# Setup by tiles of x beside the first block, and the last output product by token halves, in a three-layer transformer kernel

**Profiler page.** The page is one execution under the profiler, slowest core; times in us unless marked ns, Lnnn a source line. Parts: engine busy times, 40 slices in busy tenths (PEclk is TensorE's granted clock), DMA queues, the critical chain, the costliest instruction groups (busy, mean ns, idle before and its releaser), DMA issues.

```text
span 2056.6 us, 24806 instructions
## 1 busy us (share of the span) xinstructions
PE 1986.6 (97%) x9623; PEld 1598.5 (78%) x9623; DVE 1047.3 (51%) x1426; ACT 704.7 (34%) x1022; POOL 18.3 (1%) x57
## 2 busy tenths in 40 slices
PE   7999999999999999989999999999999969999998
PEld 5989778888888777668888887766778848888887
DVE  4544555434555454565524556665445575533544
ACT  4344332212243444342212233444433332222232
POOL 0000000000000000000000000000000000000000
PEclk9999999999999999999999999999999989999999
DMA  3421133333333221143243234112323313333322
GB/s 127 115 62 62 56 90 100 90 111 85 87 97 123 94 86 52 37 122 85 84 118 98 79 90 135 55 62 62 108 69 95 103 41 102 92 92 102 89 77 80
DMA packets 301117, 180.75 MB, mean 88 GB/s; under 512 B 19291, under 2 KB 297924, under 8 KB 301036
## 3 DMA queue, kind: packets, MB, share of 16 engines
q1 hardware_dynamic: 291345, 179.03, 29.9%
q10 hardware_dynamic: 9691, 0.63, 0.3%
HBM read 175.80 MB, written 2.75 MB: 87 GB/s over the span
## 4 chain that ended last, share of the span: by engine, by line
PE 90%; DVE 5%; ACT 3%; issue 2%; SPq 0%; DMA 0%; ACTq 0%; DVEq 0%
PE psum L1437 28%; PE psum L1439 27%; PE psum L1438 27%; PE psum L1667 1%; DVE wl L935 1%; PE psum L1619 1%; PE psum L1628 1%; PE psum L1590 1%; PE psum L1641 1%; PE psum L1704 1%; ACT wh L583 1%; PE psum L1678 1%; DVE ss L944 1%; PE psum L1557 1%; PE psum L1686 0%
## 5 line engine op out<-in xcount | busy, mean ns | idle before, releaser
L935 DVE TENSOR_TENSOR wl<-stage,wh 128x2048 fp32r<-128x2048 f32 (+3 forms) x182 | 367.5, 2020 | 131.7 <-ACT wh L583 130.9
L583 ACT CAST wh<-stage 128x2048 fp32r<-128x2048 f32 (+3 forms) x182 | 307.0, 1687 | 230.4 <-PE psum L1439 217.0
L1437 PE MATMUL psum<-x2l,wh 128*128 128x512 f32 x768 | 304.8, 397 | 12.0 <-DVE wl L935 12.0
L1437 PE MATMUL psum<-xl,wh 128*128 128x512 f32 x736 | 300.8, 409 | 10.2 <-DVE xl L950 10.1
L1439 PE MATMUL psum<-x2h,wh 128*128 128x512 f32 x768 | 301.0, 392 | 0.0
L1438 PE MATMUL psum<-x2h,wl 128*128 128x512 f32 x768 | 300.9, 392 | 0.0
L1439 PE MATMUL psum<-xh,wh 128*128 128x512 f32 x736 | 288.4, 392 | 0.0
L1438 PE MATMUL psum<-xh,wl 128*128 128x512 f32 x736 | 288.1, 391 | 0.0
L1437 PE MATMUL psum<-hidl,wh 128*128 128x512 f32 x528 | 205.7, 390 | 2.6 <-DVE wl L935 2.6
L1438 PE MATMUL psum<-hidh,wl 128*128 128x512 f32 x528 | 205.4, 389 | 0.0
L1439 PE MATMUL psum<-hidh,wh 128*128 128x512 f32 x528 | 205.4, 389 | 0.0
(11 more groups left out here) (268 smaller groups left out, 2508.0 us busy)
## 6 DMA issues: line engine op xcount, KB each, us to landing
stage<-in_ffn_w_gate_dram SPq DMA_DIRECT2D x44, 512.0 KB, 4.0
stage<-in_ffn_w_up_dram SPq DMA_DIRECT2D x44, 512.0 KB, 5.2
stage<-in_w_in_dram SPq DMA_DIRECT2D x40, 512.0 KB, 4.1
stage<-in_a_w_in_dram SPq DMA_DIRECT2D x24, 512.0 KB, 4.8
stage<-in_ffn_w_down_dram SPq DMA_DIRECT2D x32, 384.0 KB, 4.1
stage<-in_w_gate_dram SPq DMA_DIRECT2D x22, 512.0 KB, 4.0
stage<-in_w_up_dram SPq DMA_DIRECT2D x22, 512.0 KB, 5.3
stage<-in_ffn_w_down_dram SPq DMA_DIRECT2D x32, 320.0 KB, 3.7
```

Source lines behind the costliest of these rows:

```text
L583: nc.scalar.copy(wh[:, par, 0:n], stage[:, par, 0:n]).then_inc(w_hi, 1)
L935: vec.tensor_tensor(wl[:, par, 0:n], stage[:, par, 0:n], wh[:, par, 0:n].bitcast(F32), ALU.subtract).then_inc(w_lo, 1)
L1437: mm(out, a_hi, b_lo, start=start, stop=False)
```

**Old kernel.**

| | before |
|---|---|
| time, median of 3 | 2057.65 us |
| profiled execution | 2058.3 us, span 2056.6 us |
| mean granted TensorE clock | 0.988 |
| TensorE busy | 1986.6 us (97%) |
| TensorE weight loads | 1598.5 us (78%) |
| VectorE busy | 1047.3 us (51%) |
| ScalarE busy | 704.7 us (34%) |
| DMA, mean | 88 GB/s |

**Reference program.**

```python
def first_block(x, ...):
    h = x
    for l in range(DEPTH):
        hn = rmsnorm(h, norm_mix_g[l])
        if l < N_A_LAYERS:
            h = h + mlstm_mixer(hn, a_w_in[l], a_b_gate[l], a_g_head[l], a_w_out[l])
        else:
            h = h + chunked_relpos_attention(hn, b_w_q[j], b_rel_bias[j], b_w_o[j], k_sh, v_sh)
        h = h + swiglu(rmsnorm(h, norm_ffn_g[l]), ffn_w_gate[l], ffn_w_up[l], ffn_w_down[l])
    return rmsnorm(h, final_norm_g)

# second_block, one layer
h = rmsnorm_2(x, pre_mix_w[l])
proj = h @ w_in[l]
...
merged = g_a * (y_a @ w_branch_a[l]) + g_b * (y_b @ w_branch_b[l])
x = x + rmsnorm_2(merged @ w_out[l], post_mix_w[l])
h = rmsnorm_2(x, pre_ffn_w[l])
f = (jax.nn.silu(h @ w_gate[l]) * (h @ w_up[l])) @ w_down[l]
x = x + rmsnorm_2(f, post_ffn_w[l])
```

**Modification.** Setup. x is waited for tile by tile, the first five feature tiles are transposed as they come, each into a bank of its own, and the products of A_q0 and of the gate run for feature tile k as soon as its low part is there; the transposes of tiles 5 to 7 stand between them. The first two of eight slices of A_q0's weights are split ahead of the rest. The squares of x are summed over the features in token layout with an accumulator, their root and reciprocal are spread by a diagonal matrix and a product with ones, and the vectors of gains load through the ScalarE queue.

C_out and up20. The four C_out blocks run on tokens 0 to 255, then on 256 to 511; blocks 1 and 3 keep their split weights in memory of their own (w1h, w1l, w3h, w3l), so that all four are at hand for the second half. While the second half is multiplied, the first half goes through its norm, residual, split and squares, interleaved on VectorE with two weight splits. The first two up20 blocks also run by halves: both on half 0, then both on half 1. Sums over partitions are made by halves between the products.

```diff
+        HALF = [slice(0, S // 2), slice(S // 2, S)]
+        cout, up20 = st["C_out"].b0, st["up20"].b0
+        OUT_W = [(wh[:, 0], wl[:, 0]), (w1h, w1l), (wh[:, 1], wl[:, 1]), (w3h, w3l)]
+        OUT_ORDER = (0, 1, 2, 3, 0, 2, 1, 3)
 # ScalarE
+            def mixer_out():
...
+                    for a in range(2):
+                        t, q = 2 * OUT_ORDER[h] + a, 2 * h + a
...
+                        last = nc.scalar.activation(mixed[:, t, half], src, ACT.Identity,
+                                                    scale=gains[:, POSTMIX + t:POSTMIX + t + 1])
...
+                        nc.scalar.activation(work[:, q % 4, 0:S // 2], src, ACT.Square).then_inc(cs_sq, 1)
 # VectorE
+                split_out(2)
+                halves(0)
+                split_out(3)
+                vec.memset(ssx[:, :], 0.0).then_inc(xp_zero, 1)
+                for h in range(1, 4):
+                    halves(h)
+                dve.wait_ge(fin_res, DT)
+                mixer_rs(0)
+                tiles(0, 0, 2)
+                halves(4)
+                tiles(0, 2, 4)
+                split(up20, 0, SLOT)
+                halves(5)
+                tiles(0, 4, 7)
+                split(up20 + 1, 1, SLOT)
+                halves(6)
+                tiles(0, 7, 10)
+                halves(7)
+                mixer_rs(1)
+                tiles(1, 0, 10)
+                ffn_rs(0)
+                split(up20 + 2, 0, SLOT)
+                ffn_rs(1)
+                vec.memset(ss[:, :], 0.0).then_inc(ss_zero, 1)
+                dve.wait_ge(xp_rs, 2)
+                epilogue("up20", up20, 0, 0)
 # TensorE, C_out and up20
+                for h in range(8):
...
+                    if h == 0:
+                        for k in range(DT):
+                            for a in range(2):
+                                last = half_product(h, a, (k,))
+                    else:
+                        half_product(h, 0)
+                        if h == 4:
+                            pe.wait_ge(cs_add, 8)
+                            mm(psum[:, 4, HALF[0]], ones[:, :], ss[:, HALF[0]], start=True, stop=True).then_inc(pm_sum, 1)
+                        last = half_product(h, 1)
...
+                for b in range(2):
+                    pe.wait_ge(w_lo, up20 + b + 1)
+                    pe.wait_ge(cs_sq, 14 + 2 * b)
+                    half_up(b, 0, 0)
+                    if b == 0:
+                        pe.wait_ge(cs_add, 16)
+                        mm(psum[:, 5, HALF[1]], ones[:, :], ss[:, HALF[1]], start=True, stop=True).then_inc(pm_sum, 1)
+                    else:
+                        pe.wait_ge(xp_add, 8)
+                        mm(psum[:, 6, HALF[0]], ones[:, :], ssx[:, HALF[0]], start=True, stop=True).then_inc(xp_sum, 1)
+                    half_up(b, 0, 1)
+                for k in range(DT):
+                    for a in range(2):
+                        last = half_up(0, 1, a, (k,))
+                last.then_inc(mm_done, 1)
+                half_up(1, 1, 0, range(2))
+                pe.wait_ge(xp_add, 16)
+                mm(psum[:, 7, HALF[1]], ones[:, :], ssx[:, HALF[1]], start=True, stop=True).then_inc(xp_sum, 1)
+                half_up(1, 1, 0, range(2, DT))
+                half_up(1, 1, 1).then_inc(mm_done, 1)
 # TensorE, setup
-                multiply("A_q0", 0, 0, True)
-                norm_total(0)
+                for k in range(DT):
+                    if k >= 1 and k + 5 < DT:
+                        tile_turn(k + 5)
+                    pe.wait_ge(n_lo, k + 1)
+                    if k == 0:
+                        pe.wait_ge(q0_lo, 1)
+                    if k == 2:
+                        pe.wait_ge(w_lo, 1)
+                    for a in range(2):
+                        c = k * 256 + a * P
+                        last = three(psum[:, a, :], wh[:, 0, c:c + P], wl[:, 0, c:c + P], xh[:, k, :], xl[:, k, :],
+                                     k == 0, k == DT - 1)
...
+                    last = three(psum[0:16, 7, :], wgh[:, k, :], wgl[:, k, :], xh[:, k, :], xl[:, k, :],
+                                 k == 0, k == DT - 1)
...
+                pe.wait_ge(x_diag, 1)
+                for t in range(TT):
+                    last = mm(psum[:, 4, t * P:(t + 1) * P], ones[:, :], dg[:, t, :], start=True, stop=True)
+                last.then_inc(x_rs, 1)
                 multiply("A_k0", 1, 1, False)
-                turn_rs(0)
...
-            pe.wait_ge(x_in, 16 * TT)
-            for k in range(DT):
...
+            for t in range(TT):
+                pe.wait_ge(x_in[t], 16)
+                for k in range(5):
+                    last = nc.tensor.transpose(psum[:, 2 + k, t * P:(t + 1) * P], xin[:, t, k * P:(k + 1) * P],
+                                               ident[:, :])
```

More of the change, by code:

```diff
@@ L512, in _ @@
             sp.wait_ge(tab_out, 16)
-            for name in list(st)[2:]:
+            for name in list(st)[3:]:
                 if name == "A_o0":
@@ L598, in outputs @@
                     tile = {"C_out": mixed, "down21": acc}.get(name, res)[:, bass.ds(t, 1), :]
-                    act.wait_ge(ss_added, t + 8 * EVENT[name] - (3 if two else 1))
+                    used = t + 8 * EVENT[name] - (3 if two else 1)
+                    if not isinstance(used, int) or used > 0:
+                        act.wait_ge(ss_added, used)
                     if name == "down11" and (not isinstance(t, int) or t >= 2):
@@ L660, in linear @@
                 last = s.blocks // 2 - 1
-                if last:
+                if begun:
+                    finish(0, 1)
+                elif last:
                     step(0, 0)
@@ L819, in feed_forward, with split_out, halves, mixer_root @@
                 linear(f"down{f}1")
+            def split_out(b):
+                act.wait_ge(w_loaded[b % 2], ((cout + b) // 2 + 1) * 32 + merges_before(st["C_out"], 0) * 16)
+                if b != 1:
+                    act.wait_ge(mm_done, cout)
+                nc.scalar.copy(OUT_W[b][0][:, 0:SLOT], stage[:, b % 2, 0:SLOT]).then_inc(w_hi, 1)
+            def mixer_out():
+                merges = merges_before(st["C_out"], 0)
+                def halves(h):
+                    if h < 4:
+                        act.wait_ge(cs_done, h + 1)
+                    else:
+                        act.wait_ge(mm_done, cout + h - 3)
+                    for a in range(2):
+                        t, q = 2 * OUT_ORDER[h] + a, 2 * h + a
+                        half = HALF[h // 4]
+                        src = psum[:, 2 * (h % 2) + a, 0:S // 2]
+                        last = nc.scalar.activation(mixed[:, t, half], src, ACT.Identity,
+                                                    scale=gains[:, POSTMIX + t:POSTMIX + t + 1])
+                        if h == 7 and a == 1:
+                            last.then_inc(block_out, 4)
+                        if q >= 4:
+                            act.wait_ge(cs_add, q - 3)
+                        nc.scalar.activation(work[:, q % 4, 0:S // 2], src, ACT.Square).then_inc(cs_sq, 1)
+                def mixer_root(h):
+                    act.wait_ge(pm_sum, h + 1)
+                    nc.scalar.activation(rsm[:, HALF[h]], psum[:, 4 + h, HALF[h]], ACT.Sqrt, bias=eps[:, 0:1]
+                                         ).then_inc(pm_root, 1)
+                def ffn_root(h):
+                    act.wait_ge(xp_sum, h + 1)
+                    nc.scalar.activation(rs[:, HALF[h]], psum[:, 6 + h, HALF[h]], ACT.Sqrt, bias=eps[:, 0:1]
+                                         ).then_inc(xp_root, 1)
+                def tiles(h, t0, t1):
+                    for t in range(t0, t1):
+                        y = 8 * h + t
+                        act.wait_ge(xp_res, y + 1)
+                        nc.scalar.activation(xh[:, t, HALF[h]], res[:, t, HALF[h]], ACT.Identity,
+                                             scale=gains[:, PREFFN + t:PREFFN + t + 1]).then_inc(xp_hi, 1)
+                        if y >= 4:
+                            act.wait_ge(xp_add, y - 3)
+                        nc.scalar.activation(work[:, t % 4, S // 2:S], res[:, t, HALF[h]], ACT.Square).then_inc(xp_sq, 1)
+                def split_ahead(b):
+                    act.wait_ge(w_loaded[b % 2], ((up20 + b) // 2 + 1) * 32 + merges * 16)
+                    act.wait_ge(mm_done, cout + b + 1)
+                    nc.scalar.copy(wh[:, b % 2, 0:SLOT], stage[:, b % 2, 0:SLOT]).then_inc(w_hi, 1)
+                split_out(2)
[3 more added lines that the diff above has]
+                    halves(h)
+                mixer_root(0)
+                halves(4)
+                tiles(0, 0, 2)
+                split_ahead(0)
+                halves(5)
+                tiles(0, 2, 5)
+                split_ahead(1)
+                halves(6)
+                tiles(0, 5, 8)
+                halves(7)
+                mixer_root(1)
+                tiles(1, 0, 8)
+                ffn_root(0)
```

(183 more changed lines are left out.)

193 lines of the change are left out of this document (116 added, 77 removed).

**Estimate beforehand.** Outside a few seams TensorE was taken to bound the kernel; gains of 9 us and 0.6 us in the setup and 13 us from C_out to up20, about 23 us together, gave 2034.5 us, in 8 of 10 cases 2028 to 2042 us.

**After the run.** Change in run time: -1.3%.

| | before | after |
|---|---|---|
| time, median | 2057.68 us (2056.06 to 2058.41) | 2029.91 us (2029.56 to 2031.41) |
| ratio | | 0.9868, 95% interval 0.9850 to 0.9885 |
| profiled execution / span | 2058.3 / 2056.6 us | 2029.76 / 2028.0 us |
| TensorE busy | 1986.6 us (97%) | 1980.8 us (98%) |
| TensorE mean granted clock | 0.988 | 0.992 |

What follows compares the result with a forecast made beforehand.

Steps and rivals of the forecast that it cites:

- a first product at about 12 us: Setup: products may start at about 12 us, once one tile of x is copied, scaled and split; before, 30.39 us.
- the second weight block at about 33 us: Setup: the next block after the first products and new sums starts at about 33 us, which removes 9 us.
- 0.6 us for transposes that disappear: Setup: the transposes of rs are no longer needed, a further gain of 0.6 us.
- 1.5 us put down for a low clock at the start: Setup: a slow TensorE clock during the first products costs perhaps 1.5 us.
- 26.7 us of waits, norms and low clock: C_out to up20: 24.8 us of norms and waits plus 1.9 us of clock tail, mostly hidden by token halves.
- 3.8 us: C_out to up20: 576 products of 256 columns come every 0.120 us, not 0.113, a cost of 3.8 us.
- 1.7 us for four half sums: C_out to up20: sums made by token halves cost 1.7 us.
- 8 us of new waits: C_out to up20: last merged tile 1, tiles 6 and 7 2, second half's norm 4, first up block's epilogue 1 us.
- 13 us: C_out to up20: the net gain left after the costs of halves and new waits, 13 us.
- 2 us on tiles 6 and 7 of the first half: C_out to up20: VectorE is late with these two tiles, a new wait of 2 us.
- 4 us on the second half's norm: C_out to up20: TensorE waits for the norm of the second token half, a new wait of 4 us.
- The strongest way to the other side: VectorE falls behind in the seam, weight loads queued behind x hold the setup: about 2062 us; chance of slower 0.02.

**Why the prediction was right in its direction and range, and which term was off.**

**The cause.** Each of the two gains is TensorE working during a stretch in which it used to wait for ScalarE and VectorE, or to run at the lower clock behind such a wait. The kernel became 27.8 us faster (2057.7 to 2029.9 us). With the setup alone it took 2047.2 us, so by the runs the setup gives 9.9 us and the pass from C_out to up20 (the seam) 17.3 us; by the traces of the two kernels it is 9.9 us and 17.7 us. In the seam TensorE's waits fell from 18.3 us to 2.9 us, and the granted clock from C_out's last product on rose from 0.82 to 1.00.

**The setup, right in mechanism, with two small terms that nearly cancel.** Forecast was a first product at about 12 us, the second weight block at about 33 us instead of 42.1 us, a gain of 9 us, plus 0.6 us for transposes that disappear. The trace has 12.28 us and 32.38 us, and the second block is 9.7 us earlier. The third block is 9.9 us earlier, so the transposes that disappeared gave 0.2 us and not 0.6 us: two small products took their place between the two blocks. The 1.5 us put down for a low clock at the start are there: the first eight products take 1.6 us more than at the later pace of 0.23 us, most of them 0.43 us apart; the granted clock of 12.2 to 15.6 us is 0.50, the 1.2 GHz level. With the products held back until all of x was split, the kernel took 2041.5 us, 11.5 us more, which is the whole gain of the setup and a little beyond. This cause is shown.

**The pass from C_out to up20, right in mechanism, a term mis-sized.** The forecast took 26.7 us of waits, norms and low clock, subtracted 3.8 us since products of 256 columns come every 0.120 us, 1.7 us for four half sums and 8 us of new waits, and got 13 us. The first three terms hold. The 288 products of 512 columns before, 0.227 us each, leave 26.7 us of the seam's 92.1 us. In the trace after, 256-column products are 0.12 us apart, and the seam takes 74.35 us, of which 576 x 0.120 = 69.1 us are products; 1.7 us of sums and the waits below leave 0.6 us. The step that failed is the 8 us of new waits: there are 2.9 us (0.82 us for the last merged tile, 0.52 us for the sum of the second half, 1.54 us for the epilogue of the first up20 block). The forecast had put 2 us on tiles 6 and 7 of the first half and 4 us on the second half's norm. Two things were missed. VectorE handles a half tile in 1.40 us and starts the second half's scaling at 1649.8 us; and TensorE reaches that half only after 11.5 us of up20 products on half 0, themselves pushed back by 1.3 us of earlier waits and by the half sums. With 5.8 us of those products taken away (the first block finished before the second begins) the kernel took 2034.2 us, 4.3 us more: only then does the second half's norm lie open. In place of 13 us the seam gave 17.3 us by the runs.

**How the seam's gain divides.** With C_out multiplied block by block, the halves, instructions and memory the same, nothing of the first half's norm can run beside C_out, and the kernel took 2040.0 us, 10.1 us more. The traces say where the time lies; each row is one execution:

| kernel | median of its runs | first C_out product | C_out to third up20 block | last down product to end |
|---|---|---|---|---|
| before | 2057.7 us | 1606.58 | 92.1 us | 14.7 us |
| changed | 2029.9 us | 1595.63 | 74.35 us | 14.7 us |
| new setup alone | 2047.2 us | 1596.16 | 91.8 us | 12.8 us |
| C_out block by block | 2040.0 us | 1595.56 | 86.5 us | 13.4 us |
| first up20 block finished first | 2034.2 us | 1597.14 | 78.4 us | 12.8 us |
| setup's products held back | 2041.5 us | 1607.18 | 74.4 us | 14.5 us |

So the first half's norm running beside the second half's C_out products gives 10.1 us by the runs and 12.2 us by this stretch. The rest, 7.2 us by the runs and 5.6 us by the stretch, remains without that overlap. It belongs to the package of half-length steps (a reciprocal of 256 columns takes 1.75 us, one of 512 took 3.35 us), gains and squares taken straight from PSUM, and up20 products beginning on half 0; the first up20 product follows C_out's last by 6.2 us instead of 12.4 us. Which of the three carries how much was not tried, and stays open. The last column is the same code in every kernel and differs by up to 1.9 us from one execution to another, so a difference of up to 2 us between the times of whole executions says little by itself.

**What the prediction did not have.** 1.1 us of the span's difference lie in stretches that the change left alone. Most of it is in the first feed-forward part. TensorE's waits for split weights there are 6.6 us in all before and 6.5 us after, but the granted clock of a stretch of 10 us about its start was 0.66 before and 0.83 after, and its first down product is 10.8 us earlier where its first up product was 9.8 us earlier. From the one to the other it took 135.8 us in the kernel before and in the one with the setup's products held back, and 134.8 to 135.2 us in the four whose first feed-forward part starts 9 to 10 us earlier. These are single executions, but all six sort by how early this part starts. So this 1 us comes with the setup's gain, and it is part of why holding the products back cost more than 9.9 us; what in the timing sets that clock stays open.

**The strongest way to the other side** was VectorE falling behind with twice as many instructions, at about 2062 us. It did not happen: there are twice as many instructions in the seam, and each takes a little over half the time from start to start.

**What to carry to other kernels.**

Where a chain of norm and split lies between two products that need all of the first, cut it along a dimension that neither reduces over (here the tokens), and put the other half's products over it; then lay out both engines' queues on one clock, and check the order of the products after it too: moving 5.8 us of filler cost 4.3 us. When sizing what remains, let delays that come early push the later deadlines out as well, instead of adding each wait as if TensorE had not waited before. In this setup the gain lay in starting the first product on the first tile: faster preparation by itself (all of x split 3.8 us earlier, the products still held until then) gave nothing.

**What the runs showed of the hardware that was not expected.**

- Cutting VectorE's work in halves cost it little. One add of 128x256 takes 0.42 us by its duration, more than half of the 0.68 us of 128x512, but in a queue of ready instructions halves start 0.33 us apart in the changed kernel, where a whole one was followed by the next after 0.60 us in the kernel before:

```profile
1629.28 0.42 DVE L1205 TENSOR_TENSOR mixed<-mixed,rsm 128x256 f32<-128x256 f32 x1
1629.61 0.42 DVE L1210 TENSOR_TENSOR res<-res,mixed 128x256 f32<-128x256 f32 x1
...
1664.44 0.68 DVE L1407 TENSOR_TENSOR res<-res,mixed 128x512 f32<-128x512 f32 x1
1665.04 0.74 DVE L1409 SCALAR_TENSOR_TENSOR mixed<-mixed,gains,rs 128x512 f32<-128x512 f32 x1
```

  The Trainium skill, VectorE: DVE Perf Modes, section The TRN2 errata, gives (N+151)/0.96 ns for a float32 tensor_tensor and 691 ns for 512 elements; by the same formula 256 elements take an estimated 424 ns. The durations here agree. The same section warns that many small tiles pay the fixed part each time; from start to start this trace shows a smaller part of it, about 0.07 us for the second half of an add (two halves 0.67 us, the whole 0.60 us).
- What a wait costs afterwards varies. After the same idle time of 4.72 us ahead of the second up20 block, eight products came 0.43 us apart in the kernel before and six in the kernel with the new setup alone. At the end of the kernel, in the same code and after the same wait of 2.17 us, 42 TensorE instructions were busy for 8.27 us at a granted clock of 0.70 in the changed kernel and for 5.00 us at 0.98 in the one that finishes the first up20 block first, and the end came 1.9 us sooner. The two lines have the columns of the table below:

```profile
2013.30:2028.00 14.70, 8.27 (x42) 7.65 (x40) 7.55 (x11) 1.53 (x3) 0.00 (x0) 0.70 0.35 143
2018.70:2031.50 12.80, 5.00 (x42) 4.37 (x40) 7.09 (x11) 1.53 (x3) 0.00 (x0) 0.98 0.40 164
```

  The Trainium skill, TensorE: Matmul & The Clock Gate, Part 1, says that the number of slow matmuls at a start is run-variable; these traces agree.
- In the run with the products held back the granted clock reads 1.00 from 22.4 to 26 us, while the products come 0.43 us apart, the pace that they have elsewhere at a granted clock of 0.50, the 1.2 GHz level. There the spacing of the products tells more than the clock's row. Busy time by stretch in that run; the columns are the stretch, its length, busy time and instructions of PE, PEld, DVE, ACT and POOL, the granted clock, and the DMA share and rate:

```profile
22.40:24.00 1.60, 1.55 (x4) 1.28 (x5) 0.00 (x0) 1.53 (x3) 0.00 (x0) 1.00 0.00 0
24.00:26.00 2.00, 2.00 (x6) 1.00 (x5) 1.60 (x7) 2.00 (x2) 0.00 (x0) 1.00 0.00 0
```
